# The last load of a decoder-layer kernel in three pieces, its closing statistics in two products, and fifteen tiny loads at the end

## The chip, the cores and the metric

The kernel runs on the eight cores of one Trainium2 chip. Every core works on its own 64 of the 512 positions and none speaks to another. The time of an execution is that of its slowest core, in microseconds of device time. Lower is better.

## What is computed

One layer of a decoder, cut to what matters here. Two causal token mixers and their gates come first; then comes a layer norm, a feed-forward part with squared ReLU, and a second layer norm:

```python
D_MODEL, SEQ, D_FF = 1024, 512, 4096
def layer_norm(x, g, b):
    mu = jnp.mean(xf, axis=-1, keepdims=True)
    var = jnp.mean(jnp.square(xf - mu), axis=-1, keepdims=True)
    y = (xf - mu) * lax.rsqrt(var + LN_EPS) * g + b

proj = x @ w_in                                   # projections of both mixers and their gates
mixed = (g[:, :, 0] * y_a + g[:, :, 1] * y_b) @ w_out
h = layer_norm(ALPHA * x + mixed, ln1_g, ln1_b)
f = jnp.square(jax.nn.relu(h @ w_ff1)) @ w_ff2
return layer_norm(ALPHA * h + f, ln2_g, ln2_b)
```

## The kernel before

All numbers are float32. A core holds its 64 rows as a [128, 512] block: partitions 0 to 63 hold columns 0 to 511 of the rows, partitions 64 to 127 hold columns 512 to 1023 of the same rows. The work is a list `STEPS`, and each engine walks through the same list and does its own share. The steps that use weights are called units. A unit of the feed-forward part (`ff1`, `ff2`) is one [128, 1024] block of weights, 512 KB, and costs TensorE two matmuls of 512 columns (`rows_1024`, by way of `halves`, L924): one for each half of the partitions of the result. The profile records each of these float32 matmuls twice, so a unit shows as four records and a pair of units as eight.

Weights come on the DMA queue of SyncE (SP) alone, in loads of two units, 1 MB, for all of `z`, `o`, `out`, `ff1` and `ff2`. `GROUPS` names the sizes. `ff2` has 32 units, and so the list of sizes `[2] * 31 + [1] * 2` ends, for it, after 16 pairs: the last load of the kernel is a pair too (units 30 and 31). `LOADS`, `SLOT` and `BEFORE` give each load its place in SBUF and the step that must be over before SP may issue it. The last one waits for unit 19 of `ff1`.

The second half of the kernel is: 32 units of `ff1` in four blocks, each followed by ReLU, transposes and a square (`hidden`); then 32 units of `ff2` that accumulate in `bank[2]`; then the second norm, `norm(1)` and `norm_end(1)`, and the stores.

A norm must join the two partition halves of a row. DVE makes mean and variance of each half (`bn_stats` L812, `bn_aggr` L813). TensorE multiplies them by two constant matrices: `average` gives the mean of the two halves in both, `difference` the distance of a half's mean from that average. These are three products of one column each: average of the means (L1156, to `bank[5]`), average of the variances (L1157), and difference of the means (L1158), the last two to `bank[0]`. One semaphore, `stat_ps`, tells of all three. DVE then squares the difference and adds epsilon (L819), ScalarE adds the variance and takes the root (L606), DVE inverts it (L824). Between these, in the second norm only, DVE writes (x - mean) * gain in one operation of 512 columns (L822), and waits for it before it inverts. The end is rows * (1 / deviation) + bias in two column halves (L835). Each half is stored at once by two DMAs, one of SP (L420, partitions 0 to 63) and one of ScalarE (L617, partitions 64 to 127).

Of the kernel before, what the change touches and what calls it, by code (L numbers as in the profile page):

```python
# [21 lines left out]
ALU = mybir.AluOpType  # L22
# [73 lines left out]
STEPS += [("res", 1)] + [("ff2", k) for k in range(4)] + [("hidden", NFB - 1)] + [("ff2", k) for k in range(4, KF)]  # L96
STEPS += [("norm", 1), ("norm_end", 1)]
UNITS = [u for u in STEPS if u[0] in ("dv", "kv", "qa", "dk", "dq", "uq", "ukv", "z", "o", "out", "ff1", "ff2")]
# [3 lines left out]
for _u in UNITS:  # L102
    if _u[0] in ("dv", "kv", "dk"):
        ITEMS.append(_u)
    elif _u[0] == "ukv":
# [7 lines left out]
WIDTH = {"xdv": S + DW, "kv": KVR, "qa": 2 * QL, "dk": DW, "uq": 2 * QL, "dq": 2 * DW, "ukv": NKVL * DW, "z": FB, "o": FB, "out": FB, "ff1": FB, "ff2": FB}  # L113
GROUPS = {"xdv": [1, 1, 2, 2, 2], "kv": [2, 6], "qa": [2] * 2, "dk": [4] * 2, "uq": [3], "dq": [2] * 2, "ukv": [2],
          "z": [2] * 8, "o": [2] * 4, "out": [2] * 4, "ff1": [2] * 16, "ff2": [2] * 31 + [1] * 2}
# [127 lines left out]
def layer_kernel(nc, a, out):  # L243
    st, early, late_keys = ExitStack(), ExitStack(), ExitStack()
    with st:
# [19 lines left out]
        eps = sb("eps", [P, 2])  # L265

# [79 lines left out]
        stat_set, stat_ps, var_set, dev_set = (sem(n) for n in ("stat_set", "stat_ps", "var_set", "dev_set"))  # L346
        rows_set, ht_ps, ht_first, ht_second = sem("rows_set"), sem("ht_ps"), sem("ht_first"), sem("ht_second")
        f_read, f_ps, f_set = sem("f_read"), sem("f_ps"), sem("f_set")
        out_done = sem("out_done")
# [119 lines left out]
        def _(act):  # L469
# [206 lines left out]
        def _(dve):  # L676
# [132 lines left out]
            def norm(n):  # L809

                dve.wait_ge(unit_done, UN[(("out", KD - 1), ("ff2", KF - 1))[n]] + 1)
                link(nc.vector.bn_stats(bns[:, n, :], bank[2][:, :]))  # L812
                nc.vector.bn_aggr(mv[:, n, :], bns[:, n, :]).then_inc(stat_set, 1)  # L813

            def norm_end(n):
                buf, mean = rows[:, n, :], bank[5][:, 0:1]

                dve.wait_ge(stat_ps, n + 1)
                nc.vector.tensor_scalar(std[:, n, 0:1], bank[0][:, 1:2], bank[0][:, 1:2], LN_EPS, ALU.mult, ALU.add).then_inc(var_set, 1)  # L819
                if n == 1:  # L820
                    dve.wait_ge(gain_set, 2)
                    link(nc.vector.scalar_tensor_tensor(out=buf, in0=bank[2][:, :], scalar=mean, in1=lng2[:, :], op0=ALU.subtract, op1=ALU.mult))  # L822
# [9 lines left out]
                else:  # L832
                    for c in range(2):
                        cs = slice(c * S // 2, (c + 1) * S // 2)
# [43 lines left out]
        def _(pe):  # L878
# [112 lines left out]
            def ff2(k, u):  # L991
                if k % FT == 0:
                    pe.wait_ge(f_set, k // FT + 1)
                return rows_1024(ff[:, k // FT * FT + place_of(k % FT), :], u, bank[2], False, k == KF - 1)

            USE = {"kv": kv_unit, "dv": dv, "dk": dk, "qa": q_a, "dq": dq, "uq": uq}
            USE_1024 = {"z": z, "o": o, "out": out_proj, "ff1": ff1, "ff2": ff2}
# [151 lines left out]
            def norm(n):  # L1149
# [142 lines left out]
```

## Time and profile before

| | us |
|---|---|
| time, median of 2 runs (209.59 to 210.56) | 210.07 |
| the profiled execution's own time | 210.03 |
| its span on the slowest core, core 3 (first to last instruction) | 208.1 |
| spans of the eight cores | 205.7 to 208.1 |
| PE (TensorE matmul) busy | 188.2 (90%) |
| DVE (VectorE) busy | 59.4 (29%) |
| ACT (ScalarE) busy | 60.5 (29%) |
| DMA, mean over the span | 310 GB/s, 64.50 MB |

How to read it: times are of one execution. A line such as L924 is a line of the kernel before. PE is the matmul, PEld the load of its stationary operand, SPq and ACTq the queues on which SyncE and ScalarE issue DMAs. The share "DMA" is the mean busy share of the core's 16 DMA engines, so 0.06 means that one of the 16 is busy. A "releaser" is what ended a wait. The chain that ended last goes back from the last instruction to what released it, and so on.

### The profile page before, as it was taken

How to read it: one execution, taken by the hardware profiler on the slowest of the kernel's cores; microseconds unless marked ns; L12 is line 12 of the kernel's file. 1: busy time of each engine (PE TensorE's matmuls, PEld its weight loads, DVE VectorE, ACT ScalarE, POOL GpSimd, SP SyncE). 2: the span in 40 equal slices, each digit the busy share in tenths (PEclk: the TensorE clock that was granted, in tenths of full speed). 3: DMA queues.
4: the chain of work that ended last, by engine and by line, in shares of the span. 5: the costliest groups of instructions: out<-in, count | busy, mean ns of one | idle time of the engine just before them, and what ended most of it. 6: DMA issues, size and time to landing. Idle time of an engine off the chain costs nothing.

```text
span 208.1 us, 2654 instructions; the slowest of 8 cores (205.7 to 208.1 us)
## 1 busy us (share of the span) xinstructions
PE 188.2 (90%) x1065; PEld 106.8 (51%) x1065; DVE 59.4 (29%) x133; ACT 60.5 (29%) x131; POOL 17.4 (8%) x28
## 2 busy tenths in 40 slices
PE   3499999999999999999999788889999999999560
PEld 0389889899976567253445353423333353332120
DVE  0354974556433024524224231330000000000013
ACT  3254904584500247332533540201112111000000
POOL 0251300000730042200000000000000000000000
PEclk9999999999999999999999999769999999999996
DMA  4999999999999999999999999999999999999301
GB/s 100 262 331 327 331 339 340 337 342 342 327 346 340 337 340 350 323 342 340 334 342 332 320 342 339 340 346 334 350 337 327 346 353 335 346 345 337 142 5 50
DMA packets 9989, 64.50 MB, mean 310 GB/s; under 512 B 1269, under 2 KB 1655, under 8 KB 2682
## 3 DMA queue, kind: packets, MB, share of 16 engines
q1 hardware_dynamic: 9520, 64.12, 91.6%
q10 hardware_dynamic: 458, 0.23, 0.4%
q8 instruction: 8, 0.13, 0.2%
q14 instruction: 3, 0.02, 0.0%
HBM read 64.08 MB, written 0.26 MB: 309 GB/s over the span
## 4 chain that ended last, share of the span: by engine, by line
PE 69%; DMA 19%; ACT 5%; DVE 3%; issue 2%; DVEq 0%; SPq 0%; ACTq 0%
PE bank L924 31%; PE bank L892 26%; DMA late_raw_loads_of_values<-in_w_ff 16%; DMA raw_loads<-in_w_xdv 3%; PE bank L1110 2%; PE bank L1100 2%; PE bank L1124 1%; ACT kv_then_probabilities L569 1%; PE bank L1193 1%; DVE bn_statistics L812 1%; PE bank L1092 1%; PE bank L1167 1%; PE bank L1172 1%; ACT L569 1%; PE bank L1146 1%
## 5 line engine op out<-in xcount | busy, mean ns | idle before, releaser
L892 PE MATMUL bank<-weight_parts,x_t 128*128 128x288 f32 (+1 forms) x168 | 31.9, 354 | 3.1 <-DVE weight_parts L686 3.1
L892 PEld LDWEIGHTS bank<-weight_parts,x_t 128*128 128x128 f32 x168 | 28.1, 200 | 8.2 <-DVE weight_parts L686 4.6
L924 PE MATMUL bank<-raw_loads,x_own 128*64 128x512 f32 (+2 forms) x128 | 22.2, 480 | 0.0
L812 DVE BATCH_NORM_STATS2 bn_statistics<-bank 128x6 f32<-128x512 f32 x2 | 1.4, 698 | 71.1 <-PE bank L924 71.1
L686 DVE TENSOR_TENSOR weight_parts<-raw_loads,weight_parts 128x512 fp32r<-128x512 f32 (+1 forms) x28 | 17.6, 662 | 12.8 <-ACT weight_parts L486 12.8
L486 ACT ACTIVATE weight_parts<-raw_loads 128x512 fp32r<-128x512 f32 (+1 forms) x28 | 15.0, 569 | 15.9 <-DMA raw_loads<-in_w_dk 4.9
L924 PE MATMUL bank<-raw_loads,hidden_t 128*64 128x512 f32 x72 | 16.5, 597 | 2.6 <-DMA raw_loads<-in_w_ff 2.6
L892 PE MATMUL bank<-x_t,weight_parts 128*128 128x384 f32 x96 | 17.8, 339 | 0.0
L892 PEld LDWEIGHTS bank<-x_t,weight_parts 128*128 128x128 f32 x96 | 16.5, 188 | 0.9 <-issue 0.9
L924 PE MATMUL bank<-raw_loads,h_t 128*64 128x512 f32 x72 | 16.0, 593 | 0.0
L924 PEld LDWEIGHTS bank<-raw_loads,x_own 128*64 128x64 f32 x128 | 8.2, 136 | 7.9 <-issue 6.4
L606 ACT ACTIVATE deviation<-bank,deviation 128x1 f32<-128x1 f32 x2 | 0.5, 261 | 39.3 <-DVE deviation L819 39.3
L924 PEld LDWEIGHTS bank<-raw_loads,hidden_t 128*64 128x64 f32 x72 | 4.9, 136 | 13.3 <-issue 9.0
L924 PEld LDWEIGHTS bank<-raw_loads,h_t 128*64 128x64 f32 x72 | 5.2, 137 | 9.7 <-issue 9.7
L454 POOL TENSOR_SCALAR q_a_then_bias<-distance,attention_constants 128x384 f32<-128x384 f32 x4 | 5.9, 1484 | 48.2 <-PE bank L1027 27.4
L686 DVE TENSOR_TENSOR x_t<-raw_loads,x_t 128x512 fp32r<-128x512 f32 x8 | 5.5, 688 | 10.2 <-ACT x_t L486 10.1
L924 PE MATMUL bank<-late_raw_loads_of_ring,h_t 128*64 128x512 f32 x24 | 7.0, 739 | 1.4 <-DVE h_t L829 1.4
L623 ACT ACTIVATE projection_halves<-bank 128x512 f32<-128x512 f32 x4 | 2.4, 597 | 18.2 <-PE bank L924 18.2
L924 PE MATMUL bank<-late_raw_loads_of_ring,hidden_t 128*64 128x512 f32 x32 | 7.0, 592 | 0.0
L486 ACT ACTIVATE x_t<-raw_loads 128x512 fp32r<-128x512 f32 x8 | 5.0, 625 | 6.5 <-DMA raw_loads<-in_w_xdv 6.5
L627 ACT ACTIVATE hidden_t<-bank 128x512 f32<-128x512 f32 x4 | 2.4, 597 | 15.0 <-PE bank L1193 15.0
L892 PE MATMUL bank<-kv_t,weight_parts 128*128 128x512 f32 x24 | 6.0, 400 | 0.0
(174 smaller groups left out, 210.0 us busy)
## 6 DMA issues: line engine op xcount, KB each, us to landing
raw_loads<-in_w_ff SPq DMA_DIRECT2D x18, 1024.0 KB, 33.2
raw_loads<-in_w_z SPq DMA_DIRECT2D x8, 1024.0 KB, 22.4
late_raw_loads_of_ring<-in_w_ff SPq DMA_DIRECT2D x7, 1024.0 KB, 32.7
raw_loads<-in_w_xdv SPq DMA_DIRECT2D x3, 1024.0 KB, 16.7
raw_loads<-in_w_out SPq DMA_DIRECT2D x3, 1024.0 KB, 24.9
late_raw_loads_of_values<-in_w_ff SPq DMA_DIRECT2D x3, 1024.0 KB, 31.8
raw_loads<-in_w_dk SPq DMA_DIRECT2D x2, 1024.0 KB, 26.0
raw_loads<-in_w_dq SPq DMA_DIRECT2D x2, 1024.0 KB, 30.6
```

The source lines that it names most:

```text
L454: nc.gpsimd.tensor_scalar(bias[:, j % 2, :], distance[:, 0:DKEYS], const("slope")[:, j:j + 1], None, ALU.mult).then_inc(pchain, 1)
L486: nc.scalar.activation(high, src, copy).then_inc(w_high, 1)
L569: nc.scalar.activation(prob[:, n, 0:w], src, ACT.Exp, bias=nm[:, n:n + 1], scale=factor, accum_out=rs[:, n:n + 1]).then_inc(exp_set, 1)
L623: nc.scalar.activation(zraw[:, b % 2, 0:S], bank[6 + b % 2][:, :], ACT.Relu).then_inc(f_read, 1)
L627: nc.scalar.activation(ff[:, b * FT:(b + 1) * FT, :].rearrange("p k n -> p (k n)"), bank[5 - b % 2][:, :], ACT.Square).then_inc(f_set, 1)
L686: nc.vector.tensor_tensor(dst, src, high.bitcast(F32), ALU.subtract).then_inc(signal, 1)
L812: link(nc.vector.bn_stats(bns[:, n, :], bank[2][:, :]))
L892: ins = nc.tensor.matmul(out_, stationary(s), moving(m), start=first and n == 0, stop=last and n == 2)
L924: ins = nc.tensor.matmul(acc[c * OWN:(c + 1) * OWN, 0:w], stationary, raw_place(brought)[:, at:at + w], start=first, stop=last)
L1092: nc.tensor.matmul(bank[n][:, :], qr3[:, j * P:(j + 1) * P], kr3[:, :], start=True, stop=False)
L1100: ins = nc.tensor.matmul(bank[n][to:to + 64, 0:w], q[head, 2 * in_half + half_of, :], k[head, j, :], start=g < PAIRS, stop=True)
L1110: ins = nc.tensor.transpose(bank[2 + g % 2][:, t * P:(t + 1) * P], prob[:, g % 2, t * P:(t + 1) * P], ident[:, :])
```

## The change

It has four parts.

1. The last `ff2` pair is taken apart. Unit 30 is loaded alone (512 KB). Unit 31 becomes two units of a new kind, `end`: `end.0` has the first 256 columns of each half of the weights' 1024, `end.1` the other 256 of each (256 KB each, laid out by the host). Each is used by two matmuls of 256 columns. The three loads go into three places of SBUF that the pair's neighbourhood had free; `end.1` waits for unit 21 of `ff1` in place of 19.
2. In both norms the two products with `average` become one with two columns, which has its own semaphore `mean_ps`. `difference` is the second product. Epsilon moves into the root's bias, and the average of the variances into DVE's small operation.
3. In the second norm, (x - mean) * gain is made in two column halves: the first one ahead of DVE's small operation, as soon as `mean_ps` is set, the second behind it. The wait for them stands ahead of the last two operations and no longer ahead of the inversion.
4. SP issues fifteen loads of 1, 2, ... 15 rows of 64 bytes from `ident` into a new tile `probe` that nobody reads, behind the last weights and ahead of its two stores. At the very end it waits for them.

```diff
-STEPS += [("res", 1)] + [("ff2", k) for k in range(4)] + [("hidden", NFB - 1)] + [("ff2", k) for k in range(4, KF)]
+STEPS += [("res", 1)] + [("ff2", k) for k in range(4)] + [("hidden", NFB - 1)] + [("ff2", k) for k in range(4, KF - 1)]
+
+STEPS += [("end", 0), ("end", 1)]
...
-          "z": [2] * 8, "o": [2] * 4, "out": [2] * 4, "ff1": [2] * 16, "ff2": [2] * 31 + [1] * 2}
+          "z": [2] * 8, "o": [2] * 4, "out": [2] * 4, "ff1": [2] * 16, "ff2": [2] * 15 + [1], "end": [1] * 2}
...
+            for k in range(1, 16):
+                sp.dma_start(probe[0:k, 16 * k:16 * k + 16], a["ident"][0:k, 0:16]).then_inc(probe_in, 16)
             for c in range(2):
                 cs = slice(c * S // 2, (c + 1) * S // 2)
                 sp.wait_ge(rows_set, 2 + c)
                 sp.dma_start(out[:, cs], rows[0:OWN, 1, cs]).then_inc(out_done, 16)
+            sp.wait_ge(probe_in, 15 * 16)
             sp.wait_ge(out_done, 64)
...
-                nc.scalar.activation(std[:, n, 1:2], bank[0][:, 0:1], ACT.Sqrt, bias=std[:, n, 0:1]).then_inc(dev_set, 1)
+                nc.scalar.activation(std[:, n, 1:2], std[:, n, 0:1], ACT.Sqrt, bias=eps[:, 1:2]).then_inc(dev_set, 1)
...
+                dve.wait_ge(mean_ps, n + 1)
+                if n == 1:
+
+                    dve.wait_ge(gain_set, 2)
+                    nc.vector.scalar_tensor_tensor(out=buf[:, halves[0]], in0=bank[2][:, halves[0]], scalar=mean, in1=lng2[:, halves[0]],
+                                                   op0=ALU.subtract, op1=ALU.mult).then_inc(centred, 1)
                 dve.wait_ge(stat_ps, n + 1)
-                nc.vector.tensor_scalar(std[:, n, 0:1], bank[0][:, 1:2], bank[0][:, 1:2], LN_EPS, ALU.mult, ALU.add).then_inc(var_set, 1)
+                nc.vector.tensor_scalar(std[:, n, 0:1], apart, apart, variance, ALU.mult, ALU.add).then_inc(var_set, 1)
                 if n == 1:
-                    dve.wait_ge(gain_set, 2)
-                    link(nc.vector.scalar_tensor_tensor(out=buf, in0=bank[2][:, :], scalar=mean, in1=lng2[:, :], op0=ALU.subtract, op1=ALU.mult))
+                    nc.vector.scalar_tensor_tensor(out=buf[:, halves[1]], in0=bank[2][:, halves[1]], scalar=mean, in1=lng2[:, halves[1]],
+                                                   op0=ALU.subtract, op1=ALU.mult).then_inc(centred, 1)
...
+            def end(n, u):
+                w = S // 2
+                landed(u)
+                return halves(ff[:, KF - 1 - (KF - 1) % FT + place_of((KF - 1) % FT), :], u, slice(0, FB // 2), bank[2][:, n * w:(n + 1) * w], False, n == 1)
...
-                nc.tensor.matmul(bank[5][:, 0:1], average[:, :], mv[:, n, 0:1], start=True, stop=True)
-                nc.tensor.matmul(bank[0][:, 0:1], average[:, :], mv[:, n, 1:2], start=True, stop=True)
-                nc.tensor.matmul(bank[0][:, 1:2], difference[:, :], mv[:, n, 0:1], start=True, stop=True).then_inc(stat_ps, 1)
+                nc.tensor.matmul(bank[5][:, 0:2], average[:, :], mv[:, n, :], start=True, stop=True).then_inc(mean_ps, 1)
+                nc.tensor.matmul(bank[0][:, 0:1], difference[:, :], mv[:, n, 0:1], start=True, stop=True).then_inc(stat_ps, 1)
```

TensorE's last instructions of the program, before (`hidden_t` is the stationary operand, the raw loads are the weights):

```order
L924 MATMUL bank<-raw_loads,hidden_t 64x512 x24
L924 MATMUL bank<-late_raw_loads_of_values,hidden_t 64x512 x4
L1156 MATMUL bank<-mean_variance_of_halves,average 128x1
L1157 MATMUL bank<-mean_variance_of_halves,average 128x1
L1158 MATMUL bank<-mean_variance_of_halves,difference 128x1
```

and of the changed program:

```order
L938 MATMUL bank<-raw_loads,hidden_t 64x512 x24
L938 MATMUL bank<-late_raw_loads_of_values,hidden_t 64x512 x2
L938 MATMUL bank<-late_raw_loads_of_values,hidden_t 64x256 x4
L1175 MATMUL bank<-mean_variance_of_halves,average 128x2
L1176 MATMUL bank<-mean_variance_of_halves,difference 128x1
```

Of the last pair's four matmuls two stay as they were, two became four of half the width, and one small product is gone.

VectorE's last instructions, before:

```order
L812 BN_STATS bn_statistics<-bank 128x6
L813 BN_AGGR mean_variance_of_halves<-bn_statistics 128x2
L819 TENSOR_SCALAR deviation<-bank 128x1
L822 SCALAR_TENSOR_TENSOR rows<-bank,ln_gain 128x512
L824 RECIPROCAL deviation<-deviation 128x1
L835 SCALAR_TENSOR_TENSOR rows<-rows,deviation,ln_bias 128x256 x2
```

and of the changed program:

```order
L819 BN_STATS bn_statistics<-bank 128x6
L820 BN_AGGR mean_variance_of_halves<-bn_statistics 128x2
L830 SCALAR_TENSOR_TENSOR rows<-bank,ln_gain 128x256
L833 TENSOR_SCALAR deviation<-bank 128x1
L835 SCALAR_TENSOR_TENSOR rows<-bank,ln_gain 128x256
L838 RECIPROCAL deviation<-deviation 128x1
L849 SCALAR_TENSOR_TENSOR rows<-rows,deviation,ln_bias 128x256 x2
```

Half of the wide operation moved ahead of the small one (TENSOR_SCALAR).

## Rows read from the trace of the kernel before

**Rows 1.** Cores: span in us, mean granted TensorE clock of each.
```profile
core 3: 208.1 us, clock 0.974
core 4: 205.7 us, clock 0.964
```
**Rows 2.** Chain that ended last, core 3, from 150 us: start us, us, what.
```profile
164.99 34.25 DMA late_raw_loads_of_values<-in_w_ff
...
199.29 1.96 PE bank L924 x8
...
201.27 0.71 DVE bn_statistics L812
...
202.33 0.35 PE bank L1156 x2
202.69 0.22 PE bank L1157 x2
202.91 0.24 PE bank L1158 x2
```
**Rows 3.** Windows, core 3: PE, PEld, DVE, ACT, POOL busy, clock, DMA share, GB/s.
```profile
186.00:188.00 2.00, 2.00 (x12) 0.64 (x10) 0.00 (x0) 0.00 (x0) 0.00 (x0) 1.00 0.98 307
196.00:198.00 2.00, 1.47 (x8) 0.48 (x8) 0.00 (x0) 0.00 (x0) 0.00 (x0) 1.00 0.09 37
```
**Rows 4.** Timeline of PE, core 3, the last two pairs: start us, us, what.
```profile
196.81 1.94 PE L924 MATMUL bank<-raw_loads,hidden_t 128*64 128x512 f32 x8 [0.53 <-DMA raw_loads<-in_w_ff]
199.29 1.94 PE L924 MATMUL bank<-late_raw_loads_of_values,hidden_t 128*64 128x512 f32 x8 [0.54 <-DMA late_raw_loads_of_values<-in_w_ff]
```
**Rows 5.** DMA queues, core 3, 196.42 to 199.3 us: all packets in it.
```profile
DMA packets 11, 0.07 MB, mean 23 GB/s; under 512 B 3, under 2 KB 3, under 8 KB 3
```
**Rows 6.** The same two pairs on core 0.
```profile
194.91 1.94 PE L924 MATMUL bank<-raw_loads,hidden_t 128*64 128x512 f32 x8 [0.75 <-DMA raw_loads<-in_w_ff]
197.51 1.94 PE L924 MATMUL bank<-late_raw_loads_of_values,hidden_t 128*64 128x512 f32 x8 [0.67 <-DMA late_raw_loads_of_values<-in_w_ff]
```
**Rows 7.** PE groups by form, core 3: busy, mean ns of one, idle before.
```profile
L924 PE MATMUL bank<-raw_loads,hidden_t 128*64 128x512 f32 x72 | 16.5, 597 | 2.6 <-DMA raw_loads<-in_w_ff 2.6
L924 PE MATMUL bank<-raw_loads,x_own 128*64 128x256 f32 x32 | 3.7, 382 | 0.0
```
**Rows 8.** Timeline of PE, core 3: back-to-back stretches of 512 and of 256 columns.
```profile
185.49 4.89 PE L924 MATMUL bank<-raw_loads,hidden_t 128*64 128x512 f32 x22
63.80 6.25 PE L924 MATMUL bank<-raw_loads,x_own 128*64 128x256 f32 x44
```
**Rows 9.** Timeline, core 3, the end of the second norm.
```profile
203.17 0.22 DVE L819 TENSOR_SCALAR deviation<-bank 128x1 f32<-128x1 f32 x1 [0.98 <-PE bank L1158]
203.31 0.75 DVE L822 SCALAR_TENSOR_TENSOR rows<-bank,ln_gain 128x512 f32<-128x512 f32 x1
203.43 0.26 ACT L606 ACTIVATE deviation<-bank,deviation 128x1 f32<-128x1 f32 x1 [29.73 <-DVE deviation L819]
204.09 0.16 DVE L824 RECIPROCAL deviation<-deviation 128x1 f32<-128x1 f32 x1
204.29 0.88 DVE L835 SCALAR_TENSOR_TENSOR rows<-rows,deviation,ln_bias 128x256 f32<-128x256 f32 x2
204.80 1.16 SPq L420 DMA_DIRECT2D out_y<-rows  x2
```
**Rows 10.** DVE groups by form: busy, mean ns of one, idle before.
```profile
L796 DVE TENSOR_TENSOR gates_t<-bank,columns 128x512 f32<-128x512 f32 x2 | 1.4, 692 | 1.9 <-PE bank L1146 1.9
L806 DVE TENSOR_TENSOR mixed_a<-bank,gates_t 128x256 f32<-128x256 f32 x2 | 0.8, 421 | 3.3 <-PE bank L1141 3.3
```
**Rows 11.** Timeline of SP's queue, core 3, the last five weight loads.
```profile
154.44 10.51 SPq L414 DMA_DIRECT2D raw_loads<-in_w_ff  x4
164.99 0.69 SPq L414 DMA_DIRECT2D late_raw_loads_of_values<-in_w_ff  x1
```
**Rows 12.** DMA queues and issues, core 3, 199.3 to 208.1 us: packets, MB, share; us to landing.
```profile
q1 hardware_dynamic: 160, 0.13, 6.0%
...
out_y<-rows SPq DMA_DIRECT2D x2, 64.0 KB, 2.0
out_y<-rows ACTq DMA_DIRECT2D x2, 64.0 KB, 2.3
```

More of the change, by code:

```diff
@@ L95 @@
     STEPS += [("ff1", _b * KD + k) for k in range(4, KD)] + [("ff1_end", _b)]
-STEPS += [("res", 1)] + [("ff2", k) for k in range(4)] + [("hidden", NFB - 1)] + [("ff2", k) for k in range(4, KF)]
+STEPS += [("res", 1)] + [("ff2", k) for k in range(4)] + [("hidden", NFB - 1)] + [("ff2", k) for k in range(4, KF - 1)]
+STEPS += [("end", 0), ("end", 1)]
 STEPS += [("norm", 1), ("norm_end", 1)]
-UNITS = [u for u in STEPS if u[0] in ("dv", "kv", "qa", "dk", "dq", "uq", "ukv", "z", "o", "out", "ff1", "ff2")]
+UNITS = [u for u in STEPS if u[0] in ("dv", "kv", "qa", "dk", "dq", "uq", "ukv", "z", "o", "out", "ff1", "ff2", "end")]
 UN = {u: n for n, u in enumerate(UNITS)}
@@ L111 @@
 NRAW, NLATE = 24, 20
-WIDTH = {"xdv": S + DW, "kv": KVR, "qa": 2 * QL, "dk": DW, "uq": 2 * QL, "dq": 2 * DW, "ukv": NKVL * DW, "z": FB, "o": FB, "out": FB, "ff1": FB, "ff2": FB}
+WIDTH = {"xdv": S + DW, "kv": KVR, "qa": 2 * QL, "dk": DW, "uq": 2 * QL, "dq": 2 * DW, "ukv": NKVL * DW, "z": FB, "o": FB, "out": FB, "ff1": FB, "ff2": FB, "end": FB // 2}
 GROUPS = {"xdv": [1, 1, 2, 2, 2], "kv": [2, 6], "qa": [2] * 2, "dk": [4] * 2, "uq": [3], "dq": [2] * 2, "ukv": [2],
-          "z": [2] * 8, "o": [2] * 4, "out": [2] * 4, "ff1": [2] * 16, "ff2": [2] * 31 + [1] * 2}
+          "z": [2] * 8, "o": [2] * 4, "out": [2] * 4, "ff1": [2] * 16, "ff2": [2] * 15 + [1], "end": [1] * 2}
 LOAD_AT, UNITS_IN, BLOCK_AT = {}, {}, {}
@@ L265, in layer_kernel @@
         eps = sb("eps", [P, 2])
+        probe = sb("probe", [16, 256])
         xt = sb("x_t", [P, KD, 2, S], F32R, early)
@@ L809, in norm @@
             def norm(n):
-                dve.wait_ge(unit_done, UN[(("out", KD - 1), ("ff2", KF - 1))[n]] + 1)
+                dve.wait_ge(unit_done, UN[(("out", KD - 1), ("end", 1))[n]] + 1)
                 link(nc.vector.bn_stats(bns[:, n, :], bank[2][:, :]))
@@ L815, in norm_end @@
             def norm_end(n):
-                buf, mean = rows[:, n, :], bank[5][:, 0:1]
-                dve.wait_ge(stat_ps, n + 1)
-                nc.vector.tensor_scalar(std[:, n, 0:1], bank[0][:, 1:2], bank[0][:, 1:2], LN_EPS, ALU.mult, ALU.add).then_inc(var_set, 1)
+                buf, mean, variance, apart = rows[:, n, :], bank[5][:, 0:1], bank[5][:, 1:2], bank[0][:, 0:1]
+                halves = [slice(c * S // 2, (c + 1) * S // 2) for c in range(2)]
+                dve.wait_ge(mean_ps, n + 1)
                 if n == 1:
                     dve.wait_ge(gain_set, 2)
-                    link(nc.vector.scalar_tensor_tensor(out=buf, in0=bank[2][:, :], scalar=mean, in1=lng2[:, :], op0=ALU.subtract, op1=ALU.mult))
+                    nc.vector.scalar_tensor_tensor(out=buf[:, halves[0]], in0=bank[2][:, halves[0]], scalar=mean, in1=lng2[:, halves[0]],
+                                                   op0=ALU.subtract, op1=ALU.mult).then_inc(centred, 1)
+                dve.wait_ge(stat_ps, n + 1)
+                nc.vector.tensor_scalar(std[:, n, 0:1], apart, apart, variance, ALU.mult, ALU.add).then_inc(var_set, 1)
+                if n == 1:
+                    nc.vector.scalar_tensor_tensor(out=buf[:, halves[1]], in0=bank[2][:, halves[1]], scalar=mean, in1=lng2[:, halves[1]],
+                                                   op0=ALU.subtract, op1=ALU.mult).then_inc(centred, 1)
                 dve.wait_ge(dev_set, n + 1)
@@ L832, in norm_end @@
                 else:
-                    for c in range(2):
-                        cs = slice(c * S // 2, (c + 1) * S // 2)
+                    for c, cs in enumerate(halves):
+                        dve.wait_ge(centred, c + 1)
                         nc.vector.scalar_tensor_tensor(out=buf[:, cs], in0=buf[:, cs], scalar=std[:, n, 2:3], in1=lnb2[:, cs],
@@ L993, in ff2 @@
                     pe.wait_ge(f_set, k // FT + 1)
-                return rows_1024(ff[:, k // FT * FT + place_of(k % FT), :], u, bank[2], False, k == KF - 1)
+                return rows_1024(ff[:, k // FT * FT + place_of(k % FT), :], u, bank[2], False, False)
+            def end(n, u):
+                w = S // 2
+                landed(u)
+                return halves(ff[:, KF - 1 - (KF - 1) % FT + place_of((KF - 1) % FT), :], u, slice(0, FB // 2), bank[2][:, n * w:(n + 1) * w], False, n == 1)
             USE = {"kv": kv_unit, "dv": dv, "dk": dk, "qa": q_a, "dq": dq, "uq": uq}
-            USE_1024 = {"z": z, "o": o, "out": out_proj, "ff1": ff1, "ff2": ff2}
+            USE_1024 = {"z": z, "o": o, "out": out_proj, "ff1": ff1, "ff2": ff2, "end": end}
             def unit(n):
@@ L1261 @@
     w["ff2"] = by_parts(np.asarray(inputs["w_ff2"])[0], 1)
+    w["end"] = w["ff2"][-1].reshape(P, 2, 2, S // 2).transpose(2, 0, 1, 3).reshape(2, P, S)
+    w["ff2"] = w["ff2"][:-1]
     w_ff1 = np.asarray(inputs["w_ff1"])[0]
```

4 lines of the change are left out of this document (2 added, 2 removed).

## Prediction

> **What bounds the kernel now.** I read the cores first: core 3 sets the time with 208.1 us, the quickest core has 205.7 [rows 1]. Then the chain that ended last: from 164.99 to 199.25 it is one DMA, the last weight load; then the last pair of units on PE, 1.96 us; then the norm [rows 2]. The windows say what kind of DMA wait this is. At 186 us all 16 DMA engines are busy (share 0.98). At 196 to 198 us the share is 0.09, so one or two engines are left [rows 3]. The other engines have finished their part of the weights, and the last one still holds back every load. In the last 2.9 us there are only 11 packets, 0.07 MB, three of them under 512 B: the remaining eight are 64 KB, a sixteenth of 1 MB [rows 5]. So a load of 1 MB lands when its slowest engine has moved eight packets of 8 KB, and this sets the distance of PE's last two starts, 199.29 - 196.81 = 2.48 us [rows 4]. PE waits 0.53 and 0.54 us ahead of these pairs, and 2.6 us in all for loads of this kind [rows 4, 7]. PE is therefore ahead of the data near the end, and what PE saves earlier comes back as a longer wait. The path is: last data, PE's work behind them, norm, stores.
>
> **1. Three loads in place of the last pair.** The bytes are the same, so to a first approximation the last of them still lands at 199.25 us. By bytes unit 30 lands 1.24 us earlier (198.01) and `end.0` 0.62 us earlier (198.63). What can start then is limited by PE. The two halves of a unit run side by side, so the eight records of a pair are four steps. A stretch of 22 records (11 steps) takes 4.89 us, and one record lasts 0.60 [rows 7, 8]: (4.89 - 0.60) / 10 = 0.429 us a step of 512 columns. A pair takes 1.94 [rows 4], that is 3 * 0.429 + 0.60 and 0.05 for its start. For 256 columns there is a stretch of 44 records, 32 of them of 256 columns and 12 of 512, which come last: (6.25 - 6 * 0.429 - 0.17) / 16 = 0.22 us a step, and one record lasts 0.38 [rows 7, 8]. Then:
> - pair 28, 29 starts as now, 196.81, and its steps are over at 196.81 + 0.05 + 4 * 0.429 = 198.58;
> - unit 30 has landed (198.01) and takes two steps, to 199.44;
> - `end.0` has landed (198.63) and takes 2 * 0.22, to 199.88;
> - `end.1` has landed (199.25): a step of 0.22 and a last record of 0.38, to 200.48.
>
> Before, the same point is 199.29 + 1.96 = 201.25 [rows 2]. The gain is **0.77 us**. The smaller last piece by itself would give 1.96 - 0.60 = 1.36, but PE, not the data, then ends last. On core 0 the two starts lie 2.60 apart [rows 6], and the same sum gives 0.89.
>
> The data have 199.88 - 199.29 = 0.59 us to spare. What can use that up is the cost of smaller packets: 8 of 4 KB and 16 of 2 KB in place of 8 of 8 KB on the slow engine. Below, no extra. Above, from the nearest row, the stores: 160 packets take 6.0% of 16 engines over 8.8 us, 8.4 us, or 0.066 for each of the 128 that hold 1 KB [rows 12]. By bytes such a packet would be 2.48 / 64 = 0.039, so 0.027 is extra. Over 16 more packets that is 0.43, and if the 8 of unit 30 pay it too, 0.65. I take 0.1: the stores come in a burst in which packets wait for each other. Up to 0.59 is hidden; the upper end costs 0.06.
>
> The Trainium skill ("DMA: Bandwidth & Descriptors", the bandwidth section) asks for loads of 1 MiB or more. It would put the three pieces at a lower rate than the pair. The rows above allow at most 0.65 us for that.
>
> The issue side is covered. SP's last loads are issued at the pace at which earlier ones land: four in 10.51 us, 2.6 each [rows 11], and the last one is issued 34.25 us before it lands, some 14 loads deep [rows 2]. Two more loads in this queue are issued perhaps 5 us later than 165.7 and still land in order at the end. The new wait for unit 21 of `ff1` lies before 165 as well.
>
> **2. One product fewer.** It takes 0.22 us (202.69 to 202.91) [rows 2]. In the first norm it shortens PE's path at 131 us; the cover is PE's 2.6 us of waiting later, so it counts as nothing. In the second norm it acts through part 3.
>
> **3. Centring in halves.** Times on the clock of before. The first product ends at 202.33 + 0.35 = 202.68, and now brings mean and variance; `difference` ends at 202.91 in place of 203.15 [rows 2]. The first half starts at 202.72. An operation of DVE that reads PSUM lasts 0.692 at 512 columns and 0.421 at 256 [rows 10], a difference of 0.27; so the half of the 0.75 lasts 0.48, and the next one can follow 0.40 after its start, as 0.88 for two says [rows 9]. The small operation starts at 203.12 (203.17 before), ScalarE 0.26 later at 203.38, and is done at 203.64. The second half starts at 203.12 + 0.14 and blocks DVE to 203.66. The inversion starts at 203.68 in place of 204.09 [rows 9]: the gain is **0.41 us**. If the small operation may not follow before the half is fully written (0.48), the gain is 0.33; without any delay behind the first half it would be 0.20 more, for the small operation could start at 202.95, but then the second half would hold DVE to about 203.5, so 0.55 is the other end.
>
> **4. Fifteen tiny loads.** SP issues them behind the last weights and ahead of the stores. A store of this queue takes 1.16 / 2 = 0.58 us to issue [rows 9]; fifteen take 8.7, and there are over 30 us between 165.7 and 203.7. On the DMA engines they stand behind the weights, so they delay none of them. The stores stand behind them. They are ready 203.7 - 199.25 = 4.4 us after the last weights. I take zero.
>
> **Sum** against the profiled execution: 210.03 - 0.77 - 0.41 = 208.85; the parts outside the span (1.9) stay. That execution is 0.04 below the median of the runs shown, so **208.9 us**, 0.6% less. About 2% is what a measurement of this kernel can tell from no change, so the forecast is "the same".
>
> **Rivals.**
> - *The data end last.* If the unit ahead is out of the way (a core whose slow engine stalls shortly before the end), the whole 1.36 counts: 210.03 - 1.36 - 0.41 = 208.3. Against it: cores 3 and 0 have 2.48 and 2.60 between starts [rows 4, 6].
> - *Small packets eat it, or nothing is gained.* With 1.36 us of extra on the slow engine, twice the bound above, only the norm's part is left, 209.6. And core 3 leads the others only by chance of a slow DMA engine; the same program gave 209.59 and 210.56. The gain could drown in this: 209.6 to 210.3.
> - *The tiny loads hold the stores (slower).* If each on the slow engine must be complete before the next starts, the price is 15 times p behind 199.25, and it decides from p = 4.4 / 15 = 0.29 us up. With a store's 2.0 us from issue to landing [rows 12] as p, the stores start at 229.3 in place of 203.7 and the time is 234.5. Against it: two stores on one queue, issued 0.58 apart, each landed in 2.0, so they overlap [rows 9, 12]. A milder form: SP's queue has room for about 14 loads, whatever their size. Then the fifteenth tiny load is issued only once the weights have landed, at about 200 to 201, and SP is still free before 203.7.
>
> The Trainium skill (the same page, rules for kernel authors) says that transfers under 64 KB mostly pay overhead, and its fixed cost is about 2 us. As an estimate by that page, fifteen in series would be 30 us; the rows on the stores contradict the series, and the price is latency that other work covers.
>
> **How the numbers follow.** 208.9 with 58%; data last 8%; gain lost or drowned 26%; the tiny loads in a form that shows 8%, half of it beyond 2%. The range leaves out the severe form and a little at each end: 207.9 to 210.4. Faster by over 2% (under 205.9) has no mechanism here: 0.02. Slower by over 2%: 0.04. Within: 0.94.
>
> **What would show it.** Right: on core 3 or whichever is slowest, PE goes without a gap from unit 30 to `end.1`, and `bn_stats` starts some 3.7 us behind the start of pair 28, 29; the inversion starts 1.35 us behind the first small product's start (1.76 before); SP has issued all tiny loads before 201 us. Wrong: PE waits for `end.1` (packets cost more or the data are later), SP issues a store late with its rows ready, or the slowest core's last pair starts at another time by more than the gain.

## The result and the profile after

| | before | after |
|---|---|---|
| time, median us | 209.51 (16 runs, 209.26 to 210.70) | 208.66 (17 runs, 207.72 to 209.30 and one of 236.85) |
| ratio of the times | 1 | 0.9942, 95% interval 0.9924 to 0.9960 |
| the profiled execution's own time | 210.03 | 208.50 |
| its span on the slowest core | 208.1 | 206.4 |

The change is worth 0.6%, which is within 2% and yet clear of chance. The median moved by 0.85 us; the ratio puts the gain at 0.0058 * 209.51 = 1.2 us (0.8 to 1.6). In the execution of 236.85 us one die's cores had a lower granted clock (0.80 to 0.86 in place of 0.97), and the ratio leaves it out; in most executions of the experiments below some cores were lowered too and ended mostly 8 to 15 us later, so times are compared there only where an interval is given.

Cores of the changed kernel: span in us and granted clock. Core 7 is now the slowest.

```profile
core 4: 206.3 us, clock 0.967
core 5: 204.4 us, clock 0.977
core 6: 205.6 us, clock 0.977
core 7: 206.4 us, clock 0.972
```

The chain that ended last on core 7: start us, us, what.

```profile
161.47 34.53 DMA raw_loads<-in_w_ff
196.01 0.04 issue
196.05 3.68 PE bank L938 x20
199.73 0.02 issue
199.76 0.71 DVE bn_statistics L819
...
200.82 0.37 PE bank L1175 x2
...
202.46 0.48 DVE rows L849
```

Before, the DMA of the very last load was in this chain, with 1.96 us of PE behind it [rows 2]. Now the DMA of pair 28, 29 is in it (issued at 161.47), and behind it PE works for 3.68 us without a stop: 20 records, the pair's eight, unit 30's four and the eight of the two `end` units. The loads of unit 30 and of both `end` units no longer appear. From the pair's start to `bn_stats` it is 199.76 - 196.05 = 3.71 us, where it was 4.46 on core 3 (201.27 - 196.81) [rows 2, 4].

PE's timeline on core 7 shows the same; the group of 12 follows at once (records overlap, so a group can start before the one ahead of it ends):

```profile
196.05 1.94 PE L938 MATMUL bank<-raw_loads,hidden_t 128*64 128x512 f32 x8 [0.99 <-DMA raw_loads<-in_w_ff]
197.82 1.89 PE L938 MATMUL bank<-late_raw_loads_of_values,hidden_t 128*64 128x512 f32 x12
```

VectorE, ScalarE and SP at the end of the norm, core 7, as in [rows 9]:

```profile
201.21 0.49 DVE L830 SCALAR_TENSOR_TENSOR rows<-bank,ln_gain 128x256 f32<-128x256 f32 x1 [0.54 <-PE bank L1175]
201.62 0.28 DVE L833 TENSOR_SCALAR deviation<-bank 128x1 f32<-128x1 f32 x1
201.81 0.48 DVE L835 SCALAR_TENSOR_TENSOR rows<-bank,ln_gain 128x256 f32<-128x256 f32 x1
201.93 0.29 ACT L613 ACTIVATE deviation<-deviation,eps 128x1 f32<-128x1 f32 x1 [27.64 <-DVE deviation L833]
202.26 0.17 DVE L838 RECIPROCAL deviation<-deviation 128x1 f32<-128x1 f32 x1
202.46 0.88 DVE L849 SCALAR_TENSOR_TENSOR rows<-rows,deviation,ln_bias 128x256 f32<-128x256 f32 x2
202.97 1.16 SPq L426 DMA_DIRECT2D out_y<-rows  x2
```

From `bn_stats` to the first store it is now 202.97 - 199.76 = 3.21 us; before, 204.80 - 201.27 = 3.53 [rows 2, 9].

SP's queue on core 7 from 164 us, as in [rows 11]:

```profile
164.00 0.44 SPq L417 DMA_DIRECT2D late_raw_loads_of_values<-in_w_ff  x1
164.48 11.40 SPq L417 DMA_DIRECT2D late_raw_loads_of_values<-in_w_end  x2
175.92 9.72 SPq L422 DMA_DIRECT2D probe<-in_ident  x15
```

The two half loads take 11.4 us to issue (8.25 for `end.0`, 3.10 for `end.1`), the fifteen tiny loads 9.72 us, 0.65 each. The loads land at 196.01 (pair 28, 29), 197.30 (unit 30), 197.96 (`end.0`) and 198.64 (`end.1`); PE comes to `end.1` at 199.11, so its data have 0.47 us to spare. SP is done at 185.6, 17 us before the first store. In the window 198.3 to 206.4 us of core 7 the queue of SP holds nine packets more than the 160 of the stores, and the stores land after the same 2.0 and 2.3 us as before [rows 12]:

```profile
q1 hardware_dynamic: 169, 0.13, 6.5%
...
out_y<-rows SPq DMA_DIRECT2D x2, 64.0 KB, 2.0
out_y<-rows ACTq DMA_DIRECT2D x2, 64.0 KB, 2.3
```

### The profile page after: what moved, and what is told of

Same layout as the page of the kernel before. It is cut to its first block, busy times and chain, and to the rows that moved or that the text cites. A ratio compares the mean times of both kernels' runs of the same rounds, so it can differ in the third digit from the quotient of the medians.

```text
span 206.4 us, 2675 instructions; the slowest of 8 cores (204.4 to 206.4 us)
## 1 busy us (share of the span) xinstructions
PE 187.5 (91%) x1065; PEld 107.0 (52%) x1065; DVE 60.0 (29%) x134; ACT 60.9 (29%) x131; POOL 17.6 (9%) x28
## 4 chain that ended last, share of the span: by engine, by line
PE 68%; DMA 20%; ACT 5%; DVE 3%; issue 2%; SPq 0%; DVEq 0%; ACTq 0%
PE bank L938 30%; PE bank L906 27%; DMA raw_loads<-in_w_ff 17%; DMA raw_loads<-in_w_xdv 3%; PE bank L1129 2%; PE bank L1119 2%; PE bank L1143 2%; ACT kv_then_probabilities L576 1%; DVE bn_statistics L819 1%; PE bank L1185 1%; PE bank L1111 1%; ACT L576 1%; PE bank L1211 1%; PE bank L1165 1%; ACT gates_t L601 1%
## 5 line engine op out<-in xcount | busy, mean ns | idle before, releaser
L613 ACT ACTIVATE deviation<-deviation,eps 128x1 f32<-128x1 f32 x2 | 0.6, 294 | 37.1 <-DVE deviation L833 37.1
```

## The experiments

The steps are read on cores whose mean granted clock was 0.96 or more, unless said otherwise. An interval of the whole time could be had for `early_singles`, `early_b`, `changed_b` and `split_b` alone; the ratios expected of the other runs were not tested. Three distances serve as the measure. They are read from the trace, core by core, in ns:

```
                start of pair 28, 29    last weight packet's end   bn_stats start      cores read
                to bn_stats start       to bn_stats start          to first store
before          4440 to 4590 (6: 4130)  2314 to 2393               3529 to 3533        0 to 7
changed kernel  3710 (5: 3660)          1501 to 1568 (5: 2108)     3210 to 3215        0 to 7
changed_b       3710, 3650              1549, 1711                 3211, 3216          6, 7
split_only      3650                    2415                       3532                4 (clock 0.952)
norm_only       4410 to 4690            2329 to 2400               3213 to 3217        4 to 7
no_tiny         3710                    1498 to 1552               3214 to 3220        4 to 7
centre_whole    3710, 3660              1492, 2345                 3329, 3325          4, 5
singles         3700 to 3720            1539 to 1657               3208 to 3214        0, 3 to 7
                (1: 5400, 2: 3650)      (1: 3289, 2: 1949)         3213, 3214          1, 2
early_singles   4230, 4420 (unit 28)    1086, 1147                 3208, 3212          4, 5
```

On core 5 of the changed kernel, and on the other cores that stand out but one, PE had still been busy with older units when pair 28, 29 landed; the one is core 1 of `singles`, which is treated there. The means of the spans of all cores at 0.96 or more, with their standard error, over all executions that shared a chip:

```
first chip:   before 206.94 +- 0.21 (17 spans)   split_only 206.00 +- 0.21 (12)   norm_only 206.48 +- 0.23 (25)
              no_tiny 205.20 +- 0.23 (20)         centre_whole 205.40 +- 0.27 (10)
second chip:  before 206.17 +- 0.11 (56)          singles 205.12 +- 0.27 (16)      early_singles 204.72 +- 0.12 (26)
```

These are means over cores that were picked by their clock, not times of the slowest, and serve only to show size and sign.

### Part 1 alone

The kernel before with the three loads in place of the last pair, and nothing else:

```diff
+STEPS += [("end", 0), ("end", 1)]
...
-          "z": [2] * 8, "o": [2] * 4, "out": [2] * 4, "ff1": [2] * 16, "ff2": [2] * 31 + [1] * 2}
+          "z": [2] * 8, "o": [2] * 4, "out": [2] * 4, "ff1": [2] * 16, "ff2": [2] * 15 + [1], "end": [1] * 2}
```

> The kernel before with part 1 alone: the last pair as unit 30, end.0 and end.1; norm and stores as before. Theory (PE ends last behind pair 28, 29): from the start of that pair to the start of bn_stats 3.7 us on every core (before: the distance of the last two starts, 2.48 or more, and 1.98), so 0.7 to 0.8 us less than before, ratio 0.9965. Rival (the last data end last): PE waits for end.1, the distance from its landing to bn_stats is 0.62, and the gain is up to 1.36, ratio 0.9935. Rival (small packets or chance eat it): ratio 1.000.

In this profile PE was behind the data on all cores, so its last 20 records follow on older ones, here on core 4:

```profile
189.65 9.61 PE L926 MATMUL bank<-raw_loads,hidden_t 128*64 128x512 f32 x44
199.09 1.89 PE L926 MATMUL bank<-late_raw_loads_of_values,hidden_t 128*64 128x512 f32 x12
```

`bn_stats` starts 3.66 us behind the start of pair 28, 29 on all eight cores (3.71 where PE starts the pair out of a wait). The norm is the old one: 3.53 us. On the undisturbed cores the mean span is 0.94 us lower, with an error of 0.29. The size agrees with the theory and does not exclude the rival (up to 1.36). Nor does this trace: as PE was late, it could not wait for `end.1` under either theory. What shows part 1 by itself, with PE in time, is the step from `norm_only` to `no_tiny` below: on one chip they differ in part 1 alone. The split was run again beside others:

> The kernel split_only once more (part 1 alone). Theory: from the last packet of the weights to bn_stats 1.5 us (before 2.38), from bn_stats to the store 3.53 as before; ratio to before 0.996.

In its profile no core had an undisturbed clock. On core 0 the granted clock was 0.82 from 140 to 200 us; PE ended 9 to 13 us behind the last data, and the split showed no gain: ratio 0.9994 (0.9967 to 1.0021). This is core 0 in windows (PE, PEld, DVE, ACT, POOL busy, clock, DMA share, GB/s); in the last of them PE is at work with no DMA at all.

```profile
140.00:200.00 60.00, 60.00 (x246) 20.92 (x244) 0.00 (x0) 4.78 (x8) 0.00 (x0) 0.82 0.90 306
200.00:210.00 10.00, 8.89 (x40) 3.07 (x37) 0.88 (x2) 0.00 (x0) 0.00 (x0) 0.81 0.00 0
```

What was expected of the step from last packet to `bn_stats`, 1.5 us, could not be read there. But that no gain of the part shows when PE is late is what the theory of the wait for data asks for.

### Parts 2 and 3 alone

```diff
-                nc.tensor.matmul(bank[5][:, 0:1], average[:, :], mv[:, n, 0:1], start=True, stop=True)
-                nc.tensor.matmul(bank[0][:, 0:1], average[:, :], mv[:, n, 1:2], start=True, stop=True)
-                nc.tensor.matmul(bank[0][:, 1:2], difference[:, :], mv[:, n, 0:1], start=True, stop=True).then_inc(stat_ps, 1)
+                nc.tensor.matmul(bank[5][:, 0:2], average[:, :], mv[:, n, :], start=True, stop=True).then_inc(mean_ps, 1)
+                nc.tensor.matmul(bank[0][:, 0:1], difference[:, :], mv[:, n, 0:1], start=True, stop=True).then_inc(stat_ps, 1)
```

with the centring in halves of the change, and the last pair in one load.

> The kernel before with parts 2 and 3 alone: two products, centring in halves; the last pair in one load, no tiny loads. Theory: from the start of bn_stats to the issue of the first store 3.21 us as in the changed kernel (before 3.53), so 0.3 us less, ratio 0.9985. The saving in the first norm at 131 us is paid back as waiting for loads and adds nothing. Rival (the first norm's saving counts too): 0.2 us more, ratio 0.9975.

The last two pairs on core 4 are as they were, a load's landing apart:

```profile
194.82 1.94 PE L931 MATMUL bank<-raw_loads,hidden_t 128*64 128x512 f32 x8 [0.91 <-DMA raw_loads<-in_w_ff]
197.29 1.94 PE L931 MATMUL bank<-late_raw_loads_of_values,hidden_t 128*64 128x512 f32 x8 [0.54 <-DMA late_raw_loads_of_values<-in_w_ff]
```

From `bn_stats` to the store it is 3.21 us on all four undisturbed cores, 0.32 less than before. The rest is untouched (2.33 to 2.40 us behind the last packet). So the two gains are separate and add. The mean span is 0.46 us lower with an error of 0.3, which cannot tell 0.3 from 0.5; whether the first norm's saving counts is not settled by it. That saving itself can be read: from `bn_stats` to the first product of `ff1` the shortest distances are 5.75 and 5.76 us with three products (`split_only`, `split_b`) and 5.58 and 5.59 with two (seven profiles), 0.17 less.

### No tiny loads

```diff
-            for k in range(1, 16):
-                sp.dma_start(probe[0:k, 16 * k:16 * k + 16], a["ident"][0:k, 0:16]).then_inc(probe_in, 16)
...
-            sp.wait_ge(probe_in, 15 * 16)
```

> The changed kernel without its fifteen tiny loads. Theory: they are covered (SP has issued the last of them 18 us before the stores), so the same as the changed kernel, ratio to before 0.994 to 0.995. Rival (they cost something behind the slowest DMA engine or at the end): 0.3 us or more faster than the changed kernel, ratio 0.993 or less.

PE on core 7:

```profile
195.31 1.94 PE L933 MATMUL bank<-raw_loads,hidden_t 128*64 128x512 f32 x8 [0.48 <-DMA raw_loads<-in_w_ff]
197.08 1.89 PE L933 MATMUL bank<-late_raw_loads_of_values,hidden_t 128*64 128x512 f32 x12
```

All distances are those of the changed kernel: 3.71, 1.50 to 1.55 and 3.21 to 3.22 us. Against `norm_only`, which lacks part 1 alone, the pair's start to `bn_stats` fell from 4.41 - 4.69 to 3.71 on all four cores, and PE goes through `end.1` without a wait; the mean span is 1.28 us lower, with an error of 0.33 (0.77 expected). So part 1 works as the theory has it.

The tiny loads do have a small price, at the end: from the first store to the end of the span it is 3.42 us in the mean of the eight cores of the changed kernel (3.38 to 3.48) and 3.36 here (3.32 to 3.45). The same holds throughout: 3.40 to 3.43 in the five profiles whose tiny loads are done before the stores, 3.34 to 3.37 in the seven without them. SP has one more semaphore to wait for at its end, and in the changed kernel's trace that record starts 0.06 us ahead of SP's next. That the wait is the whole of the price was not tested by itself. The mean span does not tell 0.06, and the expected ratio was not tested.

### Centring as before

The changed kernel, with the first half's operation taken out and the second made whole again:

```diff
-                    nc.vector.scalar_tensor_tensor(out=buf[:, halves[1]], in0=bank[2][:, halves[1]], scalar=mean, in1=lng2[:, halves[1]],
-                                                   op0=ALU.subtract, op1=ALU.mult).then_inc(centred, 1)
+                    nc.vector.scalar_tensor_tensor(out=buf, in0=bank[2][:, :], scalar=mean, in1=lng2[:, :],
+                                                   op0=ALU.subtract, op1=ALU.mult).then_inc(centred, 2)
```

> The changed kernel with the centring as before: one operation of 512 columns behind the small operation and ahead of the inversion; the merged product, the three loads and the tiny loads stay. Theory: the small operation starts with the second product, 0.2 us sooner than in the changed kernel, but the whole operation then holds DVE 0.67 us, so the inversion starts about 0.1 us later than in the changed kernel: from bn_stats to the first store 3.3 us. So the merged product brings 0.2 of the 0.32 us and the halves 0.1; the time can't be told from the changed kernel's. Rival (the halves bring all of it): 3.53 us as before.

DVE on core 4:

```profile
197.62 0.70 DVE L819 BATCH_NORM_STATS2 bn_statistics<-bank 128x6 f32<-128x512 f32 x1 [62.05 <-PE bank L934]
...
199.37 0.29 DVE L828 TENSOR_SCALAR deviation<-bank 128x1 f32<-128x1 f32 x1 [0.83 <-PE bank L1172]
199.58 0.74 DVE L831 SCALAR_TENSOR_TENSOR rows<-bank,ln_gain 128x512 f32<-128x512 f32 x1
200.24 0.15 DVE L834 RECIPROCAL deviation<-deviation 128x1 f32<-128x1 f32 x1
```

The small operation comes 1.75 us behind `bn_stats` (199.37 - 197.62); in the changed kernel 1.86 (201.62 - 199.76). But DVE is then held until 200.24, 2.62 us behind it, where the inversion of the changed kernel comes at 2.50. The distance to the store is 3.33 us. So the merged product is worth 3.53 - 3.33 = 0.20 us and the halves 0.12. Both are near what was expected; only the small operation itself is less early than expected, 0.11 us and not 0.2.

### Unit 31 in one piece

The changed kernel with units 30 and 31 as two single loads and no `end` units:

```diff
-          "z": [2] * 8, "o": [2] * 4, "out": [2] * 4, "ff1": [2] * 16, "ff2": [2] * 15 + [1], "end": [1] * 2}
+          "z": [2] * 8, "o": [2] * 4, "out": [2] * 4, "ff1": [2] * 16, "ff2": [2] * 15 + [1] * 2}
```

> The changed kernel with unit 31 in one load of 512 KB and two matmuls of 512 columns: two single units, no halves. Theory (PE ends last): the two steps of unit 31 take 0.86 and end where end.0 and end.1 did, so 3.7 us from the start of pair 28, 29 to bn_stats, as in the changed kernel; the halves bring nothing, ratio to before 0.994 to 0.995. Rival (the last data end last): the last piece takes 1.05 in place of 0.62 us, so 0.4 us slower than the changed kernel, ratio 0.9965.

PE on core 6, and the chain that ended last there:

```profile
194.19 1.94 PE L936 MATMUL bank<-raw_loads,hidden_t 128*64 128x512 f32 x8 [0.45 <-DMA raw_loads<-in_w_ff]
195.96 1.89 PE L936 MATMUL bank<-late_raw_loads_of_values,hidden_t 128*64 128x512 f32 x8
```

```profile
194.15 0.04 issue
194.19 3.68 PE bank L936 x16
197.87 0.02 issue
197.90 0.71 DVE bn_statistics L817
```

It is 3.68 us of PE for 16 records, where the changed kernel has 3.68 for 20. From the pair's start to `bn_stats` it is 3.70 to 3.72 us on six cores, as in the changed kernel. This decides between the theory and its rival: had the last data set the end, the larger last piece would have cost 0.4 us, and on these cores it cost nothing. **Of part 1, the whole gain is that the last pair was taken apart into units; the half loads bring no time**, because PE ends last. They bring room: unit 31 had landed only 0.07 to 0.19 us before PE came to it on these six cores, where `end.1` of the changed kernel had 0.45 to 0.51 on seven. Data that come 0.2 us later would have cost time in `singles`.

Core 1, the slowest of this execution, is another case. PE waited 2.24 us for pair 28, 29, and then its clock fell to half. PE's timeline there, and windows (PE, PEld, DVE, ACT, POOL busy, clock, DMA share, GB/s):

```profile
194.59 3.45 PE L936 MATMUL bank<-raw_loads,hidden_t 128*64 128x512 f32 x8 [2.24 <-DMA raw_loads<-in_w_ff]
```

```profile
192.00:194.00 2.00, 0.35 (x2) 0.00 (x0) 0.00 (x0) 0.00 (x0) 0.00 (x0) 1.00 0.87 290
196.00:198.00 2.00, 2.00 (x8) 0.67 (x6) 0.00 (x0) 0.00 (x0) 0.00 (x0) 0.50 0.02 8
```

The same 16 records took 5.38 us and not 3.68, so `bn_stats` came 5.40 us behind the pair's start: 1.7 us, more than the whole change is worth. Core 4 of `tiny_75b` shows it once more (a wait of 1.99 us, then 5.40 us), core 2 of the kernel before does not (2.25 us, then 4.46). What a long wait for data does to the clock is no part of the forecast, and whether the change alters how often it happens is open.

### More single loads ahead

The changed kernel without tiny loads, and with pair 28, 29 taken apart too:

```diff
-          "z": [2] * 8, "o": [2] * 4, "out": [2] * 4, "ff1": [2] * 16, "ff2": [2] * 15 + [1], "end": [1] * 2}
+          "z": [2] * 8, "o": [2] * 4, "out": [2] * 4, "ff1": [2] * 16, "ff2": [2] * 14 + [1] * 3, "end": [1] * 2}
```

(the line adds units 28 and 29 as single loads; unit 30 was one already)

> The changed kernel without tiny loads and with pair 28, 29 as two single loads too: 28, 29, 30, end.0, end.1. Theory: PE starts unit 28 about 1.2 us sooner, is no longer behind, and waits for the data again; the end then comes 0.6 us (a step of 0.22 and a record of 0.38) behind the landing of end.1, which is 0.4 to 0.5 us less than the changed kernel, ratio to before 0.992. Rival (PE's own pace or smaller packets limit the end anyway): the same as the changed kernel or slower, ratio 0.9945 or more.

PE on core 4 waits for data again, 0.59 us for pair 26, 27 and 0.18 us for unit 30:

```profile
192.66 3.83 PE L933 MATMUL bank<-raw_loads,hidden_t 128*64 128x512 f32 x16 [0.59 <-DMA raw_loads<-in_w_ff]
196.67 1.94 PE L933 MATMUL bank<-late_raw_loads_of_values,hidden_t 128*64 128x512 f32 x12 [0.18 <-DMA late_raw_loads_of_values<-in_w_ff]
```

`end.1` has then landed 0.09 and 0.08 us before PE comes to it. From the last packet to `bn_stats` it is 1.09 and 1.15 us on the two undisturbed cores, 0.4 less than in the changed kernel, as expected. The ratio to the kernel before is 0.9914, but with an interval of 0.9865 to 0.9963 it holds the changed kernel's too. The two were run side by side once more:

> The kernel early_singles once more, with the changed kernel beside it on the same chip. Theory: from the last packet of the weights to bn_stats 1.1 us on every core whose last data come late (changed kernel 1.5), so 0.4 us less than the changed kernel; ratio to before 0.992. Rival: the gain behind the last packet is given back by the packets, which are smaller on one more pair, or by chance of the slowest DMA engine: the same as the changed kernel.

> The changed kernel as it is, beside the others on the same chip. Theory: 3.7 us from pair 28, 29 to bn_stats, 3.21 from bn_stats to the first store, ratio to before 0.9945.

On that chip nearly all cores had the lower clock (a mean of 0.91 to 0.93), in these kernels and in the one before. Cores 6 and 7 of `changed_b`, at 0.987 and 0.971, repeat the distances of the changed kernel (3.71 and 3.65, 3.21 and 3.22 us). On the others PE ended 9 to 14 us behind the data, and here the kernel with more single loads gave 0.9943 (0.9920 to 0.9967), the changed one 0.9933 (0.9915 to 0.9951). The extra singles show no gain there, and the rule is the same as for the split alone: what shortens the wait for the last data brings nothing that shows where PE is late. That this version beats the changed kernel with an undisturbed clock is likely by the 0.4 us of the trace, but no time here shows it. What stays open as well: the split alone gave 0.9994 on that chip and the whole change 0.9933, 1.3 us less, though the norm's steps account for 0.41 us (3.66 to 3.25 from `bn_stats` to the store at that clock) and the shorter first norm for 0.17. The difference of the two ratios is itself uncertain by some 0.7 us, so chance can be the rest.

### More tiny loads

Three times as many, and five times as many. The latter have rows of 32 bytes, as a tile for 75 loads with rows of 64 bytes does not fit into SBUF beside the rest:

```diff
-            for k in range(1, 16):
-                sp.dma_start(probe[0:k, 16 * k:16 * k + 16], a["ident"][0:k, 0:16]).then_inc(probe_in, 16)
+            for n in range(75):
+                k = n % 15 + 1
+                sp.dma_start(probe[0:k, 8 * n:8 * n + 8], a["ident"][0:k, 0:8]).then_inc(probe_in, 16)
```

> The changed kernel with 45 tiny loads in place of 15 (three of each number of rows, each to its own columns). Theory (their price is SP's issue, 9.7 us for 15, that is 0.65 each, and their cover ends at the stores): SP starts them at about 176 and is done at 176 + 45 * 0.65 = 205, where the stores are ready at 203, so 2 to 3 us slower than the changed kernel, ratio to before 1.005. Rival (the price is at the DMA engines, 11 ns a packet): the same as the changed kernel. Rival (each is done in series at 0.29 us or more behind the last weights): 199 + 45 * 0.29 = 212, 9 us or more slower.

With 45, SP issued from 173.0 - 174.3 to 197.9 - 200.4 us, 0.55 to 0.60 each and not 0.65. So the cover did not end (in the changed kernel SP's first store comes at 200.9 to 203.0 us, and here, at a clock of 0.91 to 0.92, at 210 to 213): the expectation of 2 to 3 us missed. Nor does the rival of loads in series hold: the distance from `bn_stats` to the store is 3.25 to 3.26 us, as in `changed_b` at that clock. The price of one had been taken from fifteen, some of which took longer (0.28 to 1.33 us each on core 7 of the changed kernel), perhaps as they waited for room.

> The changed kernel with 75 tiny loads in place of 15 (five of each number of rows, rows of 32 bytes so that the tile fits). Theory (the price is SP's issue, about 0.58 us each where its queue has room): started at 173 to 176, done at 173 + 75 * 0.58 = 216.5 or a little later; SP's first store is issued behind them, so up to 13 us later than ScalarE's where the rows are ready at 203, and the time is up to 13 us longer. Rival (the DMA engines set the price, 11 ns a packet): both first stores are issued together, no change.

With 75 the cover ends, on the four cores whose norm comes early enough to see it. Core 5 (clock 0.948), SP's queue and ScalarE's:

```profile
174.44 37.60 SPq L423 DMA_DIRECT2D probe<-in_ident  x75
212.09 1.16 SPq L427 DMA_DIRECT2D out_y<-rows  x2
```

```profile
201.99 1.16 ACTq L625 DMA_DIRECT2D out_y<-rows  x2
```

ScalarE stores at 201.99, SP at 212.09, though both wait for the same rows: 10.1 us late, and the core's span is 215.2. On core 4 the two are 204.08 and 210.02. So the large price of the tiny loads is SP's issue, 0.45 to 0.53 us each here, and it is paid only behind the rows' end. That the DMA engines set it is out. The time itself, 220.05 us in two executions beside 218.97 in three of the kernel before, was set by cores with a lower clock, which hid most of it; the 13 us of the forecast's upper end were not tested.

## Why the prediction held

- **The bound**: right. On core 7 the chain runs through the DMA of pair 28, 29, and the share of the DMA engines in 196 to 198 us is 0.09 again. PE waits for that pair on six of the eight cores. One reading of the issue side was off, without a price: the last load was called "some 14 loads deep", from 34.25 us at 2.48 each. Earlier loads land about 3.0 us apart, and by the landings twelve loads were under way then, ten or eleven at most of the issues that were held before. `end.1` was issued 10 us later than the pair had been, not 5.
- **Part 1, 0.77 us, PE last**: right in size and in mechanism. From the pair's start to `bn_stats` 3.71 us against 3.69 in the working; on the slowest cores the gain is 4.46 - 3.71 = 0.75. The last data had 0.45 to 0.51 us to spare on seven cores (0.59 in the working), and `singles` shows that this was enough. The small packets cost what was taken for them: the last load lands 2.59 to 2.65 us behind pair 28, 29 on these seven cores, 2.47 to 2.61 on the eight of the kernel before, in the mean 0.12 later (0.1 taken). The packets of 8, 4 and 2 KB behind 190 us take 309, 159 and 84 ns in the two traces, so 8 * 159 + 16 * 84 is 0.14 us more than 8 * 309. The bound of 0.65, worked out from the stores' packets, was far too wide.
- **Part 2, nothing in the first norm; part 3, 0.41 us**: the mechanism is right, the size a quarter too large. Measured 0.32 (3.53 to 3.21); the inversion starts 1.44 us behind the first small product's start and not 1.35. What was off is the small operation: it starts 0.41 us behind the first half, as taken (0.40), but lasts 0.28 us and not 0.22, and ScalarE follows at 0.31 and not 0.26, and takes 0.29 and not 0.26. Both were priced by rows with other operands; that the operands are the reason (three from PSUM in the small operation, a root that reads from SBUF) was not tested. The first norm is 0.17 us shorter; no run tells whether that adds anything to the time.
- **Part 4, zero**: right for the cover, 0.06 us short at the end. SP was done at 185.6 us and the stores land as before, but the kernels with tiny loads need 0.06 us more from the first store to the end of the span, which the sum left out (most likely SP's wait for them). `tiny_75b` shows where the cover ends: as an estimate, (203 - 175) / 0.50 = 56 tiny loads, or 47 at the 0.60 of `tiny_45`. The rival "held in series" would have cost 15 * 2.0 us, and is out. So is its milder form, a queue with room for a number of loads of whatever size: at 185.6 us seven weight loads and all fifteen tiny ones were under way. It is not bytes either, for the half loads were held like those of 1 MB; what the room counts is open.
- **The sum**: 208.9 forecast, 208.66 measured (207.9 to 210.4 held it). The nearness is in part luck: 210.03 and 210.07 stood for a kernel whose median over 16 runs is 209.51, so the same steps from there give 208.3, and the medians differ by 0.85 and not by the 1.18 of the forecast. By the ratio the gain is 1.2 us (0.8 to 1.6), and the measured steps add up to 0.75 + 0.32 - 0.06 = 1.0. The profiled spans fell by 1.7 (208.1 to 206.4), of which 0.76 is that pair 28, 29 started earlier on the slowest core (196.81 and 196.05), which is no step of the change and can be chance.
- **Small transfers**: the Trainium skill ("DMA: Bandwidth & Descriptors", rules for kernel authors) has transfers under 64 KB paying mostly overhead. The tiny loads' 0.50 to 0.65 us of issue each, for at most 960 bytes, agrees; that this costs next to no time here is a matter of the 17 us of cover.

## What to carry to other kernels

When the last load ends late, count what the engine behind it does from the load before: here splitting the last load only helped until PE was busy from the second last one, and the two half loads brought no time, only 0.4 us more room; in the traces, to gain more, the loads ahead had to be made smaller as well. A gain at the end of the data brought nothing where the compute engine was late. A wait of 2 us ahead of the last work halved the clock on two cores, not on a third, and cost 1.7 us there. Work on an idle queue is free up to a count that follows from issue time and the gap, and its price then falls on whatever is queued behind it; the wait for it at the end of the program costs a little all the same (0.06 us here).

## What was not expected

- A lower granted clock made PE the bound: on core 0 of `split_b` PE ran without a stop from 140 to 200 us at 0.82, and the cores' spans were 212.8 to 217.9 us. A change that shortens the wait for data then shows nothing.
- The two half loads took 11.4 us to issue although they hold 512 KB together: a load of 256 KB was held as the loads of 1 MB before it (2.6 us each [rows 11]), or longer: `end.1` 3.10 us, `end.0` 8.25. That the queue had no room is the likely reason, and was not tested by itself. They still landed in their turn.
- In the first norm the clock falls to half for some 6 us. Ahead of it, at full clock, PE was busy for 1.25 of the 2 us from 130 us on, as it waited for the norm. Core 0 of the changed kernel, windows (PE, PEld, DVE, ACT, POOL busy, clock, DMA share, GB/s):

```profile
130.00:132.00 2.00, 1.25 (x6) 1.00 (x7) 0.85 (x3) 0.24 (x1) 0.00 (x0) 1.00 1.00 332
132.00:134.00 2.00, 2.00 (x7) 0.90 (x5) 0.98 (x2) 0.11 (x2) 0.00 (x0) 0.77 1.00 348
134.00:136.00 2.00, 0.60 (x4) 0.30 (x4) 1.63 (x6) 1.23 (x4) 0.00 (x0) 0.50 1.01 340
136.00:138.00 2.00, 2.00 (x6) 0.56 (x5) 0.67 (x2) 0.00 (x0) 0.00 (x0) 0.50 1.00 360
138.00:140.00 2.00, 2.00 (x8) 0.56 (x6) 0.00 (x0) 0.00 (x0) 0.00 (x0) 0.52 1.03 344
```

The clock is at half (1.2 GHz of 2.4) from 134 to 140 us. On six of the eight cores PE makes this good later, for there it still waits for pair 28, 29; on cores 2 and 5 it does not wait.
